# Projections dealt in eighths over the places of a gated scan on one core

### What does this kernel compute?

```python
qa = heads(jax.nn.silu(a_q), A_HEADS)
f = lb32 + (1.0 - lb32) * jax.nn.sigmoid(zf)
log_f = jnp.log(jnp.maximum(f, TINY));  key = (1.0 - lb32) * jax.nn.sigmoid(-zf)
o_a = bidirectional_scan(qa, key_fwd, key_bwd, heads(a_i, A_HEADS), log_f_fwd, log_f_bwd)
y_a = (head_rms(o_a).reshape(bsz, seqlen, A_WIDTH) * norm_a_g).astype(dt) * jax.nn.sigmoid(a_g)
merged = (jax.nn.sigmoid(gate_a) * (y_a @ w_pa)
          + jax.nn.sigmoid(gate_b) * (y_b @ w_pb)
          + jax.nn.sigmoid(gate_c) * (y_c @ w_pc))
return merged @ w_out
```

### Which lines change?

Jobs in the places of a unit are dealt in eighths instead of quarters. In branch a every unit has 11 places, and the first job of a unit's list may begin in the unit before (6, 6 and 4 eighths ahead), so that the units have 22, 24, 22 and 20 eighths; `ga` 3 becomes a job of unit 3. A token-major job (`av`, `bv`, `cv`) is cut into halves of its contraction. In `scan` VectorE does the work of place `level - 1` between the products of level `level` and its score copy, where it did the work of place `level` behind the copy. This acts on branch c too. Evacuations of `aqf`, `av` and `ga` come one place later than those of `abg`. The logarithm and exponential of an early norm (`final_root`) go from a step ahead of the first unit of layer 1 into its level 0.

```diff
--- before.py
+++ after.py
@@ -64,6 +64,9 @@
 ADA_ORDER = ((1, 0, 2, 3, 4, 5), range(6), range(6))
 
 
+PARTS = 8
+
+
 def plan():
 
 
@@ -92,11 +95,16 @@
         if chunk and (kind, i) not in LAST_OUT:
             ada_chunk()
 
-    def mix(kind, layer, i, fill=()):
-        start = len(steps)
+    def mix(kind, layer, i, fill=(), ahead=0):
+        own = []
         for k, c in fill:
+            parts = [(len(steps), p) for p in range(PARTS)]
+            if ahead and not own:
+                filled["mix", kind, layer, i - 1] += parts[:ahead]
+                parts = parts[ahead:]
+            own += parts
             steps.append(("job", k, layer, c))
-        filled[("mix", kind, layer, i)] = list(range(start, len(steps)))
+        filled["mix", kind, layer, i] = own
         steps.append(("mix", kind, layer, i))
 
     def ffn(layer):
@@ -150,12 +158,11 @@
         mix("a", L, 0, (("aqf", 1), ("abg", 1)))
         if L == 1:
             steps.append(("renorm", 3))
-        mix("a", L, 1, (("aqf", 2), ("abg", 2), ("av", 1)))
+        mix("a", L, 1, (("av", 1), ("aqf", 2), ("abg", 2)), 6)
         if L == 1:
             steps.append(("renorm", 4))
-        mix("a", L, 2, (("aqf", 3), ("abg", 3), ("ga", 0)))
-        mix("a", L, 3, (("ga", 1), ("ga", 2)))
-        job("ga", L, 3)
+        mix("a", L, 2, (("ga", 0), ("aqf", 3), ("abg", 3)), 6)
+        mix("a", L, 3, (("ga", 1), ("ga", 2), ("ga", 3)), 4)
         for c in range(4):
             job("pa", L, c)
         for kind in ("bq", "bk", "bv"):
@@ -186,8 +193,7 @@
     return steps, filled
 
 
-SLOTS = {"a": (9, 9, 11, 11), "b": (6,) * 4, "c": (10, 10)}
-PARTS = 4
+SLOTS = {"a": 11, "b": 6, "c": 10}
 
 
 SPLIT2 = {"aq": 0, "af": 512, "ab": 1024, "av": 1536, "ag": 2048, "bq": 2560, "bk": 2816, "bv": 3072,
@@ -289,7 +295,7 @@
 
 
 STEPS, FILLED = plan()
-EMBEDDED = {n for x in FILLED.values() for n in x}
+EMBEDDED = {n for x in FILLED.values() for n, _ in x}
 LOADS, JOBS, PRODUCTS, FREED, WTOTAL = jobs_of(STEPS)
 
 
@@ -677,11 +683,20 @@
 
         def parts(st, slot):
 
-            jobs, slots = FILLED[st], SLOTS[st[1]][st[3]]
-            total = PARTS * len(jobs)
+            every, slots = FILLED[st], SLOTS[st[1]]
             if slot < 0 or slot >= slots:
                 return []
-            return [(jobs[x // PARTS], x % PARTS) for x in range(total * slot // slots, total * (slot + 1) // slots)]
+            return every[len(every) * slot // slots:len(every) * (slot + 1) // slots]
+
+        def ended(st, slot):
+
+            late = {slot - 1: ("abg",)} if st[1] == "a" else {slot - 1: None}
+            if st[1] == "a":
+                late[slot - 2] = ("aqf", "av", "ga")
+                if slot == SLOTS["a"]:
+                    late[slot - 1] = None
+            return [n for sl in sorted(late) for n, part in parts(st, sl)
+                    if part == PARTS - 1 and (late[sl] is None or STEPS[n][1] in late[sl])]
 
         def evacuated(*job):
 
@@ -1087,9 +1102,10 @@
                         put(SG[:, m, :], o[m][:, :], ACT.Silu)
                 elif kind in ("aqf", "abg", "av"):
 
-                    if heads_done(n):
-                        act.wait_ge(s["mixed"], heads_done(n))
-                        act.wait_ge(s["h_low"], heads_done(n))
+                    hd = heads_done(STEPS.index(("job", "aqf", layer, 0)) if kind == "av" else n)
+                    if hd:
+                        act.wait_ge(s["mixed"], hd)
+                        act.wait_ge(s["h_low"], hd)
                     a = aslot[i % 2]
                     if kind == "aqf":
                         put(a["q"][:, :], o[0][:, :], ACT.Silu)
@@ -1140,7 +1156,8 @@
                     if adds_before(n):
                         act.wait_ge(s["m_add"], adds_before(n))
                     act.wait_ge(s["mixed"], heads_done(n))
-                    act.wait_ge(s["h_low"], heads_done(n))
+                    if kind != "ga":
+                        act.wait_ge(s["h_low"], heads_done(n))
                     for m in range(2):
                         put(gate_at[GATE_AT[kind[1]][2 * i + m]][:, :], o[m][:, :], ACT.Sigmoid)
 
@@ -1167,9 +1184,8 @@
                 for n, part in parts(st, slot):
                     if part == 0:
                         begin(n)
-                for n, part in parts(st, slot - 1):
-                    if part == PARTS - 1:
-                        end(n)
+                for n in ended(st, slot):
+                    end(n)
 
             def attention(t):
 
@@ -1393,6 +1409,13 @@
                 act.wait_ge(s["gemm_done"], gemms)
                 A(YH[:, y, :], temps[2], ACT.Copy).then_inc(s["h_high"], 1)
 
+            def final_root():
+
+                act.wait_ge(s["e_sum"], 1)
+                A(er[:, :], bank[6][:, :], ACT.Ln, bias=eps[:, :], scale=1.0 / D).then_inc(s["e_ln"], 1)
+                act.wait_ge(s["e_ln"], 1)
+                A(er[:, :], er[:, :], ACT.Exp, scale=-0.5).then_inc(s["e_rstd"], 1)
+
             GB, ADDS = [0], [0]
             nrm = 0
             for n, st in enumerate(STEPS):
@@ -1450,11 +1473,6 @@
                     if st[1] < 2:
                         for k in range(4 * st[1], 4 * st[1] + 4):
                             A(esq[:, k, :], xT[:, k, :], ACT.Square).then_inc(s["e_square"], 1)
-                    elif st[1] == 2:
-                        act.wait_ge(s["e_sum"], 1)
-                        A(er[:, :], bank[6][:, :], ACT.Ln, bias=eps[:, :], scale=1.0 / D).then_inc(s["e_ln"], 1)
-                        act.wait_ge(s["e_ln"], 1)
-                        A(er[:, :], er[:, :], ACT.Exp, scale=-0.5).then_inc(s["e_rstd"], 1)
                 elif st[0] == "attn":
                     attention(st[1])
                 elif st[0] == "delta":
@@ -1493,6 +1511,8 @@
                                 copy_scores(u, e, ST, level)
                         if later and level == 0:
                             head_root(own, hd - 1, (i - 1) % 2)
+                        if st == ("mix", "a", 1, 0) and level == 0:
+                            final_root()
                         if 0 < level < 7:
                             lane_keys(u, KK, KS[:, :], level + 1)
                         if later and level == 1:
@@ -1718,11 +1738,10 @@
             def fill(st, slot):
 
                 for n, part in parts(st, slot):
-                    if part % 2 == 0:
+                    if part in (0, 2):
                         split(JOBS[n].w + 1, part // 2)
-                for n, part in parts(st, slot - 1):
-                    if part == PARTS - 1:
-                        end(n)
+                for n in ended(st, slot):
+                    end(n)
 
                 for n, part in parts(st, slot - 2):
                     if part == PARTS - 1 and STEPS[n][1] == "abg":
@@ -1960,7 +1979,6 @@
             def scan(st, u, hd, QQ, KK, g1, gt, hs):
 
                 sc0 = 7 * scan_before[st]
-                fill(st, 0)
                 for level in range(1, 9):
                     b = 2 ** (level - 1)
                     dve.wait_ge(s["lanes"], 8 * u + level)
@@ -1977,6 +1995,7 @@
                     dve.wait_ge(s["levels"], 10 * u + level + 1)
                     TT(lanes(QQ, b), lanes(QQ, b), lane_gates(g1, gt, b, False), ALU.mult
                        ).then_inc(s["decayed"], 1)
+                    fill(st, level - 1)
                     if level < 8:
                         for x, (e, ST) in enumerate(hs):
                             if level == 1:
@@ -1991,7 +2010,7 @@
                         head_scaled(st, hd - 1)
                     if st[1] == "a" and st[3] > 0 and level == 2:
                         head_low(st, hd - 1, st[3] - 1)
-                    fill(st, level)
+                fill(st, 8)
                 fill(st, 9)
                 fill(st, 10)
 
@@ -2201,7 +2220,8 @@
                     elif X[0] is AH:
                         pe.wait_ge(s["f_low"], 22 * layer + min(k0 + 8, 22))
                 if kind in TOKEN_MAJOR:
-                    for t in now:
+                    for part in now:
+                        t, half = divmod(part, 2)
                         if wd == CW:
                             dst = o[t // 2][:, CW * (t % 2):CW * (t % 2) + CW]
                         else:
@@ -2212,7 +2232,8 @@
                             xh, xl = (x[:, k0 + u, P * t:P * t + P] for x in X)
                             return ((xh, wh), (xh, wl), (xl, wh))
 
-                        last = products(dst, sides, True, True, range(j.units))
+                        last = products(dst, sides, half == 0, half == 1,
+                                        range(j.units // 2 * half, j.units // 2 * (half + 1)))
                     if now[-1] == PARTS - 1:
                         last.then_inc(s["gemm_done"], 1)
                     return
@@ -2655,7 +2676,7 @@
                 elif st[0] == "job":
                     if st == ("job", "wout", 0, 0):
```

(2 more changed lines are left out.)

### Where does the old version spend its time?

One profiled execution on the slowest core, in us unless ns is written; L12 is line 12 of the kernel. 1 busy time (PEld: TensorE's weight loads), 2 busy tenths in 40 slices (PEclk: granted clock), 3 DMA queues, 4 the chain that ended last, 5 costly groups with the idle time before them and its releaser, 6 DMA issues.

```text
span 2921.4 us, 37305 instructions
## 1 busy us (share of the span) xinstructions
PE 2781.4 (95%) x15790; PEld 2228.8 (76%) x15790; DVE 1452.7 (50%) x1885; ACT 1138.1 (39%) x1397; POOL 226.1 (8%) x196
## 2 busy tenths in 40 slices
PE   6998889999999999999999999999999999999998
PEld 4876867888877777777778888777776777788886
DVE  6485656444465544445674443655443255643322
ACT  4375334222254533436442222444425454432222
POOL 0012300000021000011010000011000110100001
PEclk8999999999999999999999999999999999999999
DMA  6530024343321142222334333311231221322221
GB/s 248 201 143 24 4 74 166 143 150 131 137 101 58 38 169 80 96 93 74 110 138 149 144 142 136 127 57 66 98 114 43 78 71 46 115 87 101 96 96 54
DMA packets 46237, 306.72 MB, mean 105 GB/s; under 512 B 5455, under 2 KB 6351, under 8 KB 12792
## 3 DMA queue, kind: packets, MB, share of 16 engines
q1 hardware_dynamic: 44584, 296.95, 28.3%
q0 software_dynamic: 1488, 7.39, 0.7%
HBM read 302.21 MB, written 2.12 MB: 104 GB/s over the span
## 4 chain that ended last, share of the span: by engine, by line
PE 84%; ACT 7%; DVE 4%; issue 3%; DMA 1%; POOL 0%; SPq 0%; ACTq 0%; DVEq 0%
PE bank L2242 64%; PE bank L2176 5%; PE bank L2557 2%; PE bank L2227 2%; PE bank L2367 2%; PE bank L2577 2%; ACT WH L936 2%; DMA raw<-in_wstream_dram 1%; DVE WL L1516 1%; PE bank L2696 1%; PE bank L2568 1%; ACT L1037 1%; PE bank L2593 1%; ACT a_KS L1353 0%; PE bank L2691 0%
## 5 line engine op out<-in xcount | busy, mean ns | idle before, releaser
L2242 PE MATMUL bank<-HH,WH 128*128 128x512 f32 (+1 forms) x2240 | 903.2, 403 | 21.9 <-DVE WL L1516 10.6
L2242 PE MATMUL bank<-HL,WH 128*128 128x512 f32 (+1 forms) x2240 | 877.6, 392 | 0.0
L2242 PE MATMUL bank<-HH,WL 128*128 128x512 f32 (+1 forms) x2240 | 877.2, 392 | 0.0
L1516 DVE TENSOR_TENSOR WL<-raw,WH 128x2048 fp32r<-128x2048 f32 (+2 forms) x263 | 488.9, 1861 | 645.7 <-ACT WH L936 644.9
L936 ACT ACTIVATE WH<-raw 128x2048 fp32r<-128x2048 f32 (+3 forms) x223 | 395.7, 1774 | 335.5 <-PE bank L2242 315.2
L2242 PEld LDWEIGHTS bank<-HH,WH 128*128 128x128 f32 (+1 forms) x2240 | 421.9, 188 | 129.3 <-issue 19.5
L2242 PEld LDWEIGHTS bank<-HL,WH 128*128 128x128 f32 (+1 forms) x2240 | 422.2, 188 | 93.7 <-issue 7.9
L2242 PEld LDWEIGHTS bank<-HH,WL 128*128 128x128 f32 (+1 forms) x2240 | 421.5, 188 | 92.6
L2242 PE MATMUL bank<-AH,WH 128*128 128x512 f32 x492 | 191.4, 389 | 0.0
L2242 PE MATMUL bank<-AL,WH 128*128 128x512 f32 x492 | 191.4, 389 | 0.0
L2242 PE MATMUL bank<-AH,WL 128*128 128x512 f32 x492 | 191.4, 389 | 0.0
(11 more groups left out here) (390 smaller groups left out, 3523.8 us busy)
## 6 DMA issues: line engine op xcount, KB each, us to landing
raw<-in_wstream_dram SPq DMA_DIRECT2D x256, 1024.0 KB, 4.9
raw<-in_wstream_dram SPq DMA_DIRECT2D x24, 512.0 KB, 3.5
raw<-in_wstream_dram SPq DMA_DIRECT2D x12, 768.0 KB, 4.3
bgam<-in_consts_dram POOLq DMA_DIRECT2D x2, 1792.0 KB, 7.1
xT<-in_x_dram SPq DMA_DIRECT2D x2, 1024.0 KB, 8.3
out_dram<-ost SPq DMA_DIRECT2D x4, 512.0 KB, 2.7
toep<-bias_dram POOLq DMA_DIRECT2D x6, 256.0 KB, 4.0
ctab<-in_cond_dram SPq DMA_DIRECT2D x2, 512.0 KB, 4.4
```

What stands on the lines that cost most here:

```text
L1516: TT(WL[:, wi % 2, now], raw[:, j.load % RAW, now], WH[:, wi % 2, now].bitcast(F32), ALU.subtract).then_inc(s["w_split"], 2 if half is Non ...
L2242: last = MM(o[m][0:cw, :], a, b, start=j.first and u == 0 and q == 0, stop=j.last and u == j.units - 1 and q == 2)
```

### What were the times without the change?

| What | Value |
|---|---|
| time, median of 3 runs | 2922.6 us (2922.0 to 2923.87) |
| the profiled execution: time, span | 2923.53 us, 2921.4 us |
| busy: PE, DVE, ACT, POOL | 2781.4, 1452.7, 1138.1, 226.1 us |
| chain of waits: share of PE, ACT, DVE | 84%, 7%, 4% |
| PE busy in 1000 to 1020 us | 16.66 us, granted clock 0.89 |
| PE busy in 1020 to 1040 us | 18.57 us, granted clock 0.93 |
| PE busy in 2060 to 2080 us | 16.18 us, granted clock 1.00 |

### What was expected?

TensorE was taken as the bound, with only idle time to win: 24 us of waits off, 9 us back for the bare chain, 15 us cut to 12 us for waits that may move, giving 2910.6 us, range 2899 to 2922 us.

### Did it help?

The kernel now needs 1.2% less time.

The kernel after the change takes 2887.78 us (median of 4 runs, 2887.6 to 2888.08) against 2923.23 us of the kernel before (4 runs, 2922.0 to 2924.36): a ratio of 0.9881 (95% interval 0.9867 to 0.9895), 35.4 us faster. The profiled execution took 2887.62 us.

What follows compares the result with a forecast made beforehand.

Steps and rivals of the forecast that it cites:

- That TensorE bounds the kernel and only its idle time can be won: Whole kernel: TensorE is the bound, matmul work stays the same, and only its small idle time can be won.
- About 12 us a layer: Head units of the first mixer: idle time taken off TensorE in each layer, 24 us in all.
- The score and square waits: First mixer: TensorE's waits for score copies and squares go, 3.7 us.
- The waits at empty places: Levels behind places without projection work, in each layer: four waits of about 1.4 us go.
- The gaps behind full places: Other key waits in the head units: some 3 us go, as splits stand behind the next decays.
- The 3 us held back because key waits might move: Final sum: the gain of 15 us was cut to 12 us, as key waits may move rather than vanish.
- The clock was left in the range: TensorE's granted clock, 0.89 from 1000 to 1020 us: counted only in the range, not in the sum.
- The bare chain ahead of the output projections: After unit 3, once in each layer: last head's serial operations stand uncovered, about 4.5 us, 9 us back in all.
- the case against the change: Strongest opposite case: bare chain costs 8 us a layer, clock falls, split delays both mixers' levels; 2926 us.
- Two eighths in each of the 44 places: Head units' places: the new deal puts two eighths, the same 12 matmuls, into each of 44.
- The split ahead of the score copy as a danger: Both mixers, in the opposite case: VectorE's split ahead of the score copy delays each level; no separate size given.

### Why was the prediction wrong?

The time fell by 35.4 us, and the forecast was a fall of 12 us. The main cause of the measured gain is that TensorE no longer waits behind the levels of the eight head units. (A unit is a head of branch a; behind each of its levels is a place where TensorE is given pieces of projections.) There were 33.5 us of idle time there, and 0.2 us are left; some 5 us lost to a lower clock in layer 1 went with it. Both halves of the change were needed for it. With the new deal of projections over the places alone, 10.9 us of the idle time stayed. With the new orders of splits and evacuations alone 25.4 us stayed, of which 7.7 us were waits for low weight parts that neither the kernel before nor the kernel after has. The stretches of the first mixer from its first level to the end of its output projections, both layers together, fell by 16.9 us with the deal alone, by 8.5 us with the orders alone, and by 29.1 us with both.

- **That TensorE bounds the kernel and only its idle time can be won** was right in the main: the matmuls are the same 15790, and most of the gain is idle time. But a lower clock and the start and stop at each gap, which count as busy time, gave some 11 us more, of which slower output projections took 5.7 us back.
- **"About 12 us a layer" of idle time taken off is the step that failed.** Measured were 18.3 us in layer 1 and 15.0 us in layer 2. The score and square waits, put at 3.7 us, were 3.8 and 3.9 us. The waits at empty places, put at four of 1.4 us, were 8.4 us in layer 1 and 4.8 us in layer 2; one wait at the start of unit 0 of layer 1 alone was 3.62 us, because an early norm stood ahead of the first lane copy on ScalarE. With the place filled and the norm left where it was, 0.87 us of that wait remained, with 1.28 us at the next level. The gaps behind full places, of which some 3 us were to go, were 6.4 us in layer 1 and 6.3 us in layer 2, and they all went. They had two causes on the other engines. In one place ScalarE had a rounding, two table loads and three evacuations, 6.1 us ahead of a lane copy: with these evacuations one place later, the gaps of 1.05 us in units 0 and 2 were absent, also with the splits put back. And VectorE did a split ahead of the decays that the next copy needs: with the splits put back there, gaps of 0.94 us came back in units 1 and 2, where they had been 1.6 us; the difference was not isolated. I had read the waits by cause, but not the idle time stretch by stretch, and not the queues of the two engines ahead of the copies that came late.
- **The 3 us held back because key waits might move** were not needed: 0.2 us of key waits are left.
- **What a gap costs beyond its idle time was left out.** In the two stretches, 33.3 us less idle time and about 5.4 us of clock, less 9.8 us of bare chain and 5.7 us of slower output projections, give 23.2 us, where 29.1 us were measured. A level behind a gap of 1.05 us started 4.83 us after the one before it, where 3.63 us is the distance without a gap: 1.20 us, 0.15 us more than the idle time. Over the 29 gaps of the eight units that makes about 4.4 us of the missing 5.9 us. This share is an estimate and was not isolated by a run.
- **The clock was left in the range, and it belonged in the sum.** Units 0 and 3 of layer 1 ran at 0.96 and 0.92 and now run at 1.00, which is 5.4 us by clock times length. It is no simple price of idle time, however: unit 3 of layer 2 had the same matmuls and the same 4.8 us of idle time, and ran at 1.00. With its gate projection it took 53.45 us and not 56.34 us, so in unit 3 the low clock cost 2.9 us, not the 3.6 us of the estimate. This part of the gain varies from run to run: of twelve more runs of the kernel before, three took 2912 us at a mean granted clock of 0.991, and the slowest took 2924.67 us at 0.986.
- **The bare chain ahead of the output projections was foreseen, and undersized.** I put it at 4.5 us a layer. It idles TensorE for 4.9 us, and the output projections behind it run at a clock of 0.89 and 0.88 and take 2.8 and 2.9 us longer: 7.7 and 7.8 us a layer, near the 8 us that stood only in the case against the change. With the last gate projection put back between unit 3 and the output projections, TensorE's 4.9 us of idle time went, the clock was 1.00, and the two stretches took 13.4 us less; that kernel ran in 2872.75 us. I had also left out a table load of 1.28 us between logarithm and exponential.
- **Two eighths in each of the 44 places** is not what the new deal gives: in each layer two places of unit 1 hold three, and two of unit 3 hold one. The levels with one show no idle time either.
- **The split ahead of the score copy as a danger** did not come true: with it, the third branch gave time (2.8 us), and with the old order and the finer cuts it lost 2.5 us.
- **What lies outside the first mixer was put at nothing**, and gave 6.7 us: 2.8 us in the third branch, 1.6 us ahead of it in layer 1, where a wait for a low weight part was 1.4 us shorter, and 2.3 us ahead of the two first units. For the last 3.9 us the cause stays open.

The bare chain, as the timeline of the kernel after shows it, from the sum matmul of the last head to the first output projections:

```profile
1030.84 1.02 PE L2614 MATMUL bank<-sqt,ones 128*128 128x512 f32 x2
1031.90 0.69 ACT L1402 ACTIVATE rrt<-bank,cols 128x512 f32<-128x512 f32 x1 [1.42 <-PE bank L2614]
1032.61 1.28 ACT L1404 ACT_TABLE_LOAD   x1
1033.90 0.63 ACT L1404 ACTIVATE rrt<-rrt 128x512 f32<-128x512 f32 x1
1034.56 0.69 DVE L2053 TENSOR_TENSOR ttt<-ttt,rrt 128x512 f32<-128x512 f32 x1 [4.75 <-ACT rrt L1404]
1035.29 0.63 ACT L1410 ACTIVATE YH<-ttt 128x512 fp32r<-128x512 f32 x1 [0.76 <-DVE ttt L2053]
...
1035.95 0.69 DVE L2056 TENSOR_TENSOR YL<-ttt,YH 128x512 fp32r<-128x512 f32 x1 [0.70 <-ACT YH L1410]
1036.79 0.76 PE L2263 MATMUL bank<-YH,WH 128*128 128x512 f32 x1 [4.92 <-DVE YL L2056]
...
1037.35 0.63 PE L2263 MATMUL bank<-YL,WH 128*128 128x512 f32 x1
...
1037.78 0.63 PE L2263 MATMUL bank<-YH,WL 128*128 128x512 f32 x1
```

Six operations stand one behind another while TensorE has nothing, and then its matmuls start 0.43 us apart instead of 0.23 us: that is 1.2 GHz instead of 2.4 GHz. The Trainium skill says on the page "TensorE: Matmul & The Clock Gate", in Part 1 on the clock gate, that the throttled state is the default and activity releases it. By that rule, filling the chain should keep the clock up, and the run with the gate projection behind unit 3 agrees: 1.00 where it was 0.89 and 0.88.

What stays open: eighths as such were not tried apart from the even places, the late evacuations not apart from the move of the early norm in unit 0 of layer 1, and the deal without the bare chain only together with the new orders.

### What carries over to other kernels?

Where filler work hides a serial chain between engines, spread it so that every place holds a little, rather than some two pieces and some none: one eighth (six matmuls 0.23 us apart, about 1.4 us) behind a level was enough here. Then look at what the filler's side work (roundings, evacuations, table loads, splits) puts in front of the chain's own operations in the queues of the other engines, and keep it to what fits behind each link. And do not use up filler ahead of a place where a serial chain stands bare: a filler job moved out of there in each layer cost 13.4 us here, more than a third of what the whole change gave.

### What did the hardware show that I had not expected?

- The same 4.8 us of idle time in unit 3 came with a granted clock of 0.92 in layer 1 and 1.00 in layer 2, while the bare chain of 4.9 us was followed by a lower clock in both layers (0.89 and 0.88). Its price was not fixed: the output projections behind the same gap of 4.92 us took 2.8 and 2.9 us longer in the kernel after, 2.5 and 2.3 us with the deal alone (clocks of 0.90 and 0.91), and 1.6 and 1.5 us with the splits put back (0.94 in both).
- A switch of ScalarE's function table took 1.3 us in all: the load at 877.80 us took 1.28 us, began 0.01 us after the rounding before it ended, and the next activation began 0.02 us after it. The Trainium skill gives on the page "ScalarE: Activation LUTs", section "What ACT_TABLE_LOAD costs", the same 1283 ns for the load and about 1380 ns of drain with each switch. This trace shows no such drain, so here the measurement decides, and a switch costs half of what that figure gives.
- A gap of 1.05 us moved the following level by 1.20 us. In an unbroken run of a projection a matmul counts as busy for 0.39 us while the next starts 0.23 us behind it, so the last one ahead of a gap keeps TensorE busy by the profile for 0.16 us in which nothing new starts; that is about the 0.15 us by which the gap is longer than its idle time.
- Twelve runs of one kernel, the kernel before, lay up to 13 us apart (2911.76 to 2924.67 us), and their mean granted clock went with it (0.991 in the three shortest, 0.986 in the longest).
